# The first stage's list schedule with other durations and finer pieces, and each engine's repeated waits left out

**Trace summary.** The page is one execution under the profiler, slowest core; times in us unless marked ns, Lnnn a source line. Parts: engine busy times, 40 slices in busy tenths (PEclk is TensorE's granted clock), DMA queues, the critical chain, the costliest instruction groups (busy, mean ns, idle before and its releaser), DMA issues.

```text
span 3337.8 us, 85336 instructions; the slowest of 8 cores (3315.8 to 3337.8 us)
## 1 busy us (share of the span) xinstructions
PE 3130.4 (94%) x32636; PEld 1844.0 (55%) x32636; DVE 984.6 (29%) x1682; ACT 1888.8 (57%) x2341; POOL 862.4 (26%) x803
## 2 busy tenths in 40 slices
PE   4799999999799989999999999979999999999998
PEld 2444444445355545555555555456767676767665
DVE  2554444446213122221321213432212121212121
ACT  1365555564799989999999999212222222222221
POOL 2644444422012111120221202232222222222222
PEclk9899999999899999999999999999999999999999
DMA  9444324311514143241431413271111111111110
GB/s 179 127 99 94 73 74 93 79 50 67 186 32 103 48 94 74 52 104 40 98 82 42 104 40 93 96 258 58 58 39 58 39 58 39 58 39 58 39 58 26
DMA packets 104192, 259.21 MB, mean 78 GB/s; under 512 B 10368, under 2 KB 51584, under 8 KB 97664
## 3 DMA queue, kind: packets, MB, share of 16 engines
q1 hardware_dynamic: 87216, 207.61, 18.9%
q0 software_dynamic: 16592, 46.14, 9.3%
HBM read 221.19 MB, written 103.83 MB: 97 GB/s over the span
## 4 chain that ended last, share of the span: by engine, by line
PE 82%; ACT 7%; issue 4%; DVE 2%; DMA 2%; POOL 1%; ACTq 0%; POOLq 0%; DVEq 0%; SPq 0%; another core or an unknown queue 0%
PE PS L2083 32%; PE PS L1702 31%; PE PS L1043 17%; ACT P L1803 4%; ACT PT L1209 2%; DMA wB<-w_kvq 1%; DMA W<-W2d 1%; PE PS L1154 1%; DVE hT L1271 1%; PE PS L1694 1%; ACT tg L1814 0%; ACT LR L1218 0%; ACT LR L1217 0%; PE PS L1740 0%; DVE mm L1826 0%
## 5 line engine op out<-in xcount | busy, mean ns | idle before, releaser
L1803 ACT ACTIVATE P<-PS 128x1024 bf16<-128x1024 f32 x1152 | 1108.9, 1031 | 58.0 <-PE PS L1702 39.3
L2083 PE MATMUL PS<-h,W 128*128 128x256 bf16 x5120 | 562.5, 273 | 2.8 <-DVE hm L1852 1.4
L2083 PE MATMUL PS<-W,UT 128*128 128x512 bf16 x2560 | 557.3, 380 | 6.6 <-DMA W<-W2d 6.6
L2083 PEld LDWEIGHTS PS<-h,W 128*128 128x128 bf16 x5120 | 500.7, 98 | 65.6 <-issue 3.7
L2139 ACT ACTIVATE rl<-PS 128x512 f32<-128x512 f32 x320 | 190.9, 597 | 561.0 <-PE PS L2083 524.0
L1209 ACT ACTIVATE PT<-PS 128x1024 bf16<-128x1024 f32 (+3 forms) x400 | 330.8, 842 | 301.5 <-PE PS L1043 299.0
L1702 PE MATMUL PS<-QT,KTA 64*128 64x512 bf16 x2304 | 450.6, 384 | 29.1 <-ACT P L1803 22.1
L2083 PEld LDWEIGHTS PS<-W,UT 128*128 128x128 bf16 x2560 | 250.7, 98 | 305.7 <-issue 9.0
L1702 PEld LDWEIGHTS PS<-VA,P 128*128 128x128 bf16 x9216 | 311.9, 98 | 174.7 <-issue 174.5
L1702 PE MATMUL PS<-VA,P 128*128 128x65 bf16 x9216 | 374.2, 194 | 15.2 <-issue 10.6
L1702 PE MATMUL PS<-h,wG 64*128 64x512 bf16 x2560 | 354.3, 377 | 5.8 <-issue 3.7
(11 more groups left out here) (149 smaller groups left out, 3441.0 us busy)
## 6 DMA issues: line engine op xcount, KB each, us to landing
X<-x SPq DMA_DIRECT2D x40, 512.0 KB, 4.8
x<-X SPq DMA_DIRECT2D x20, 1024.0 KB, 6.7
xr<-xs SPq DMA_DIRECT2D x32, 512.0 KB, 9.5
ys<-x SPq DMA_DIRECT2D x32, 512.0 KB, 3.2
xt<-xs SPq DMA_DIRECT2D x30, 512.0 KB, 4.5
HT<-hT SPq DMA_DIRECT2D x10, 1024.0 KB, 5.5
h<-HT SPq DMA_DIRECT2D x10, 1024.0 KB, 5.0
HT<-hm SPq DMA_DIRECT2D x10, 1024.0 KB, 3.9
```

The lines of the kernel that those rows point to most:

```text
L1803: e.activation(out=P2[u % N_P2][:, :, :].rearrange("p h q -> p (h q)"), in_=pair2(b), func=AF.Exp, scale=0.125).then_inc(exp2, 1)
L2083: return e.matmul(out, lhsT=l, rhs=r, start=first, stop=last, skip_group_check=True)
```

**Timings so far.**

| | before |
|---|---|
| median of 3 runs | 3348.68 us |
| the profiled execution's own time | 3339.31 us |
| its span on the slowest core | 3337.8 us |
| TensorE matmul busy | 3130.4 us (94%) |
| ScalarE busy | 1888.8 us (57%) |
| VectorE busy | 984.6 us (29%) |
| GpSimd busy | 862.4 us (26%) |

**Task.**

```python
h = rmsnorm(x, n1) * (1 + sc1) + sh1
aq, ak, av, bq, bk, bv, ga, gb = split(h @ w_in)      # aq, ak get a per-head RMSNorm and 2-D rotary
a_o = attention(aq, concat(ctx_ak, ak), concat(ctx_av, av))          # all keys, 8 heads on 2 kv heads
b_o = neighbourhood_attention(bq, bk, bv, ctx_bk, ctx_bv, nat_bias)  # 8 x 16 window plus context
m = sigmoid(ga) * (a_o @ w_br_a) + sigmoid(gb) * (b_o @ w_br_b)
x = x + g1 * (m @ w_out)
h2 = rmsnorm(x, n2) * (1 + sc2) + sh2
y = rmsnorm(x + g2 * (square(relu(h2 @ w1)) @ w2), final_g)
```

**Change tried.**

`Order1` takes over the time walk that `Order2` had: after a job its engine is free at once, its result a tail later, and a reader sees it another latency later. Job durations in `Order1` are set anew. A projection group is cut into 16 pieces of one pair of matmuls instead of 8 of two, and the wait between halves is modelled with 0.25 us instead of 0.35. Every engine gets a `Waits` object that keeps the highest value already waited for on each semaphore and leaves out a wait that asks for no more; every `e.wait_ge` in the three stages becomes `wt.wait_ge`. The order of `Order2` is still made with its own durations.

```diff
+class Waits:
+    def __init__(self, e):
+        self.e, self.seen = e, {}
+    def wait_ge(self, s, value):
+        if self.seen.get(s.name, 0) < value:
+            self.seen[s.name] = value
+            self.e.wait_ge(s, value)
...
 class Order:
-    LAT = 0.25
+    LAT = 0.15
+    PE_LAT = 0.33
+    TAIL = {"act": 0.1, "dve": 0.085, "pool": 0.05}
...
+    def lat(self, d):
+        return self.done[d] + (self.PE_LAT if d[0] in self.PE_EVENTS else self.LAT)
...
-                end = t + j[1]
-                self.free[engine] = end
+                self.free[engine] = t + j[1]
+                end = t + j[1] + self.TAIL[engine]
...
-FIRST_COST = {"M": 1.2, "CX": 0.8, "T": 1.1, "QT": 0.8}
+FIRST_COST = {"M": 0.62, "CX": 0.8, "T": 1.1, "QT": 0.8}
...
 class Order1(Order):
+    PE_EVENTS = ("M", "CX", "T", "QT", "BK", "BQ", "VQ", "KV", "BT", "S", "V")
+    HALF = 0.25
...
# durations of jobs, before -> after: XN 2.6 -> 2.3, N 1.25 -> 1.15, Q1 1.5 -> 1.22, Q2 1.8 -> 1.5,
# QP 2.0 -> 2.85, Q2B 1.7 -> 1.66, Q3 1.55 -> 2.15 (1.5 at both ends), FM 1.4 -> 1.45,
# Q4 0.85 -> 0.74 (1.1 -> 0.95), FL 1.7 -> 1.88, evictions M 0.4 -> 0.3, T 2.2 -> 1.85,
# QT 1.3 -> 0.95, VQ 1.4 -> 1.25 (2.1 -> 1.85), KV 1.3 -> 0.9 (1.2), BT 1.4 -> 1.25, others 1.25 -> 1.15
...
-            if second is not None and now >= s_end + 0.35:
+            if second is not None and now >= s_end + self.HALF:
...
-            if opened and now >= v_end + 0.35:
+            if opened and now >= v_end + self.HALF:
...
-        self.job("act", ("E", n, self.s_buf), 0.12 + 2 * w * 0.000833, deps, 0, ("E", n), self.s_buf)
+        self.job("act", ("E", n, self.s_buf), 0.055 + 2 * w * 0.000833, deps, 0, ("E", n), self.s_buf)
...
-        n_pieces = 1 if kind in WHOLE else 8
+        n_pieces = 1 if kind in WHOLE else 16
...
-        if n_pieces > 1 and self.piece == 4 and self.half_at + 0.35 > now:
+        if n_pieces > 1 and self.piece == 8 and self.half_at + self.HALF > now:
...
-                    phase = piece // 4
-                    if piece == 4:
-                        e.wait_ge(fill_half1, halves)
+                    phase, m = piece // 8, piece % 8
+                    if piece == 8:
+                        wt.wait_ge(fill_half1, halves)
                     h = hT[i % 2]
-                    for m in range(2 * piece % 8, 2 * piece % 8 + 2):
...
             def tensor_program(e):
-                p1_pe(e)
-                p2_pe(e)
-                p3_pe(e)
+                wt = Waits(e)
+                p1_pe(e, wt)
+                p2_pe(e, wt)
+                p3_pe(e, wt)
```

More of the change, by code:

```diff
@@ L119, in run @@
                     if all(d in self.done for d in j[2]):
-                        ready = max([self.done[d] + self.LAT for d in j[2]] + [0.0])
+                        ready = max([self.lat(d) for d in j[2]] + [0.0])
                         t = max(ready, self.free[engine])
@@ L293, in known @@
             return False
-        return all(self.done[d] + self.LAT <= self.now for d in deps)
+        return all(self.lat(d) <= self.now for d in deps)
     def group_ready(self, g):
@@ L472, in piece_of_group @@
         self.piece += 1
-        if self.piece == 4:
+        if self.piece == 8:
             self.half_at = now
@@ L480, in piece_of_group @@
         if kind == "M":
-            cost = 0.4
+            cost = 0.3
             if 8 <= x < 23:
@@ L486, in piece_of_group @@
         elif kind == "T":
-            cost = 2.2
+            cost = 1.85
         elif kind == "QT":
-            cost = 1.3
+            cost = 0.95
         elif kind == "VQ":
-            cost = 1.4 if i < 8 else 2.1
+            cost = 1.25 if i < 8 else 1.85
             if 4 * i + x >= 2:
@@ L498, in piece_of_group @@
         elif kind == "BT":
-            cost = 1.4
+            cost = 1.25
         else:
-            cost = 1.25
+            cost = 1.15
         self.job("dve", ("EV", g, self.fill), cost, deps, 0, ("EV", g), self.fill)
@@ L558, in __init__ @@
         self.least, self.urgent, self.third, self.room = least, urgent, third, room
[L560 to L588, removed]
     def after(self, j, end):
@@ L1034, in free1, with p1_pe @@
             if was[0] == "S":
-                e.wait_ge(exp_done, was[1] + 1)
+                wt.wait_ge(exp_done, was[1] + 1)
             elif was[0] == "A":
-                e.wait_ge(fin_mul, 2 * was[1] + 2)
+                wt.wait_ge(fin_mul, 2 * was[1] + 2)
             else:
-                e.wait_ge(evicted, was[1] + 1)
-        def p1_pe(e):
+                wt.wait_ge(evicted, was[1] + 1)
+        def p1_pe(e, wt):
             def mm(out, l, r, first, last):
                 return e.matmul(out, lhsT=l, rhs=r, start=first, stop=last, skip_group_check=True)
-            e.wait_ge(ones_set, 4)
+            wt.wait_ge(ones_set, 4)
             halves = 0
@@ L1179, in p1_pe @@
-                    if piece == 7:
+                    for half in range(2):
+                        o = half if phase == 0 else 1 - half
+                        rows = slice(64 * half, 64 * half + 64)
+                        n = 512
+                        if kind in ("BK", "BQ"):
+                            j = 2 * x + o
+                            l, r = wB[rows, 0 if kind == "BK" else 2, m, j * 128:(j + 1) * 128], h[rows, m, :]
+                        elif kind == "VQ":
+                            l = h[rows, m, x * 128:(x + 1) * 128]
+                            r = wA[rows, m, 0:512] if o else wB[rows, 1, m, :]
+                        elif kind == "BT":
+                            t = 2 * x + o
+                            l, r = h[rows, m, t * 128:(t + 1) * 128], wB[rows, 0, m, :]
+                        else:
+                            t = 2 * x + o
+                            l, r, n = h[rows, m, t * 128:(t + 1) * 128], wA[rows, m, 512:768], 256
+                        ins = mm(bank(2 * b + o, n), l, r, phase == 0 and m == 0, phase == 1 and m == 7)
@@ L1180, in p1_pe @@
+                    if piece == 15:
                         ins.then_inc(fill_done, 1)
-                    elif piece == 3:
+                    elif piece == 7:
                         ins.then_inc(fill_half1, 1)
@@ L1381, in p1_dve @@
                     if i < 8:
-                        e.wait_ge(q_add, n + 1)
+                        wt.wait_ge(q_add, n + 1)
                     else:
-                        e.wait_ge(q_gain, n + 1)
-                    e.wait_ge(q_rstd, n + 1)
+                        wt.wait_ge(q_gain, n + 1)
+                    wt.wait_ge(q_rstd, n + 1)
                     if n >= 2:
-                        e.wait_ge(fill_done, gidx[("QT", (n - 2) // 4, (n - 2) % 4 // 2)] + 1)
+                        wt.wait_ge(fill_done, gidx[("QT", (n - 2) // 4, (n - 2) % 4 // 2)] + 1)
                     if i >= 8:
@@ L1573, in p1_sp @@
                     if st[1] == 0:
-                        e.wait_ge(w_copy, 16 * N_COPY)
-                        e.wait_ge(evicted, len(groups))
-                        e.wait_ge(fill_done, len(groups))
-                        e.wait_ge(xn_ready, 40)
-                        e.wait_ge(qt_st, 16 * 8)
+                        wt.wait_ge(w_copy, 16 * N_COPY)
+                        wt.wait_ge(evicted, len(groups))
+                        wt.wait_ge(fill_done, len(groups))
+                        wt.wait_ge(xn_ready, 40)
+                        wt.wait_ge(qt_st, 16 * 8)
                         for k in range(2):
-                            e.wait_ge(ht_st[k], 16 * 5)
-                    ahead(e, st[1])
+                            wt.wait_ge(ht_st[k], 16 * 5)
+                    ahead(e, wt, st[1])
             n_ao = len(pair_units)
-            e.wait_ge(ht_st[0], 16 * 5)
-            e.wait_ge(ht_st[1], 16 * 5)
-            e.wait_ge(qt_st, 16 * 8)
+            wt.wait_ge(ht_st[0], 16 * 5)
+            wt.wait_ge(ht_st[1], 16 * 5)
+            wt.wait_ge(qt_st, 16 * 8)
             for k in range(2):
-                e.wait_ge(ao_st[k], 16 * (n_ao // 2))
-                e.wait_ge(stg_st[k], 16 * (len(stg_n) // 2))
-                e.wait_ge(skn_st[k], 16 * 4)
-                e.wait_ge(svn_st[k], 16 * 4)
-            e.wait_ge(gmod_st, 128)
+                wt.wait_ge(ao_st[k], 16 * (n_ao // 2))
+                wt.wait_ge(stg_st[k], 16 * (len(stg_n) // 2))
+                wt.wait_ge(skn_st[k], 16 * 4)
+                wt.wait_ge(svn_st[k], 16 * 4)
+            wt.wait_ge(gmod_st, 128)
             e.drain().then_inc(end_sp, 1)
@@ L1649, in build, with start2 @@
         pow_set = sem("pow_set")
-        def start2(e):
-            e.wait_ge(end_pe, 1)
-            e.wait_ge(end_act, 1)
-            e.wait_ge(end_dve, 1)
-            e.wait_ge(end_pool, 1)
-            e.wait_ge(end_sp, 1)
+        def start2(e, wt):
+            wt.wait_ge(end_pe, 1)
+            wt.wait_ge(end_act, 1)
+            wt.wait_ge(end_dve, 1)
+            wt.wait_ge(end_pool, 1)
```

(194 more changed lines are left out.)

351 lines of the change are left out of this document (174 added, 177 removed).

**Forecast.** The first stage was taken as bound by TensorE's order and handoffs, the second by nearly full TensorE and ScalarE. Gains of 27, 3 and 5 us sum to 35 of 3348.7 us: 3314 us, range 3272 to 3350 us.

**After the run.** Faster: a run takes 1.5% less time than it did.

The kernel after took 3292.19 us (median, 3290.03 for its profiled execution) against 3348.18 us for the kernel before in the same series, 56 us less. The ratio is 0.985 (95% interval 0.981 to 0.989), which is 51 us. Executions in which one die of the chip ran at a lower clock are left out of every ratio and range of times here, and where a profiled one had such a die, its means are over the four cores of the other die (4 to 7 for the run waits_only, 0 to 3 for old_dur16).

What follows compares the result with a forecast made beforehand.

Steps and rivals of the forecast that it cites:

- I take half of the 55 us: 27 us: First stage: the new list fills half of about 55 us of TensorE's idle time in waits and issue, 27 us.
- The step that priced the waits: Repeated waits: each costs ScalarE about 0.02 us and 0.04 us of issue; ScalarE is not the first stage's limit.
- In the second stage mostly new values, not repeats: about 5 us: Second stage: waits on TensorE's and ScalarE's paths are mostly new values, so about 5 us come back.
- The third stage has few repeats and stays: Third stage: few repeated waits, so its time stays.
- The 3 us for the drain of short groups under a finer mix: First stage: a finer mix overlaps the drain of short groups, counted as busy, 3 us more, without its own row.
- The rival, 3365 us by wrong durations: First stage: wrong durations double TensorE's waits for VectorE and GpSimd, about 3365 us; no chance of its own given.

Runs made afterwards that it cites:

- waits_only: The kernel before with its own lists (old durations, 8 pieces) and only the repeated waits left out: ratio 0.988, 3295.1 to 3309.5 us.
- old_dur16: The kernel after with old durations, latencies and half wait of 0.35 us in the first stage's list, 16 pieces, repeats left out: ratio 0.987.

**Why the prediction was right in its range and wrong in its reasons.**

The measured 3292.2 us lie within the predicted 3272 to 3350 us, and "within 2%" held. The gain was 56 us by the medians (51 us by the ratio) where 35 were forecast. That the time fell within the range is luck in part: 27 of the 35 us stood for the new list, which by itself gains nothing, and the waits that made most of the gain in stage 1 had no term in the sum.

- **The main cause is TensorE's repeated waits.** With the order of work as before and only the repeats left out, on all engines, the ratio was 0.988, about 39 of the 51 us. The new lists with all waits kept gave 1.0025, no gain. Leaving out the repeats on TensorE in the first stage alone gave 0.993, about 24 us. A wait that follows another on TensorE starts 0.106 us after it (median of 689) even when its semaphore is long past; 1626 such repeats in stage 1 and 1469 in stage 2 are gone. Most lie under matmuls still running, so the 1626 gave back 27.3 us, 0.017 us each.
- **The step that failed first: "I take half of the 55 us: 27 us" for the list.** It took TensorE's recorded waits for other engines as the pool from which a better list draws. The largest, for the exponentials, hardly moved (31.6 to 30.9 us), though stage 1 became 41.5 us shorter. The pool lay in holes under the modelled ends of the matmuls: over 150 to 840 us TensorE was busy 633 us before and 634 us with only the repeats left out, for 6740 and 6984 matmuls. The Trainium skill's page "Perfetto Trace Analysis", in "Per-engine timelines", says of TensorE that the profiler estimates the end of an instruction; this case's trace agrees, with holes of 0.22 us ahead of score steps for which the timeline gives no idle time.
- **The step that priced the waits: 0.02 us and 0.04 us of issue on ScalarE, which is not the limit in the first stage, and so no term there.** The price was read on the wrong engine. ScalarE's waits are recorded with 17 ns, TensorE's with 51, and TensorE's follow each other at 106 ns. The same page of the Trainium skill says under "Sequencer-only Instruction (DRAIN, etc)" that the profiler reports only the execution of such an instruction, not the wait nor what follows; the 51 recorded of 106 ns agree with that.
- **"In the second stage mostly new values, not repeats: about 5 us".** No row gave the 5 us. On TensorE 1469 of 3233 were repeats. With the old lists and all repeats left out the stage took 1197.1 us, and 1209.2 before: 12 us shorter, in the kernel after 8.5 us. With the repeats left out on TensorE in stage 1 only it stayed 1212.9 us long. The clock can be at most 2 to 3 us of these differences. The share of repeats could have been read from the code: a score step and a value step wait for the same exponential's semaphore in turn.
- **The third stage has few repeats and stays: right.** From the last exponential of stage 2 to the end it took 1235.4 us before, 1236.8 after.
- **The 3 us for the drain of short groups under a finer mix** are shown by no run. What the list gives, once the repeats are gone, is 11 us in stage 1 (853.2 to 842.5 us), and 16 pieces alone, new durations alone, or both give the same. In the kernel after up to 4.6 of these 11 us may be TensorE's clock, which stood at its half level for 14.3 us instead of 23.5. The total times of the kernel after and of the one with the repeats alone left out (0.985 and 0.988) have intervals that overlap, so this part rests on the first exponential of stage 2.
- **The rival, 3365 us by wrong durations,** did not come. With all waits kept the new list, with its 16 pieces, is slower by 0.25%, but the durations do not do it: with 8 pieces, the new durations and all waits kept the ratio was 0.9986.

The parts don't add. At the last exponential of stage 2 the new list costs 0.6 us with all waits kept (2093.3 to 2093.9 us, in the fastest of that kernel's executions), and saves 7.1 us with the repeats left out (2050.3 to 2043.2 us). Why the list helps only once the waits are gone is open. So is why, with all waits kept, 16 pieces start stage 2 8.5 us later than 8 do. At its end, in one execution of each, they were no longer behind (2093.9 and 2095.6 us), but over all executions the ratios are 1.0025 and 0.9986.

**What to carry to other kernels.**

A wait that is surely satisfied was not free on TensorE: 27 us for 1626 of them in the first stage. In code that builds its streams by a program, remember the highest value waited for on each semaphore and leave out the rest. Do this before a list schedule is tuned, as the list's gain appeared here only with the waits gone. And judge a stretch of TensorE by the matmuls done in it, or by the distance from one start to the next, since in one stretch of 690 us busy time stayed the same while 3.6% more matmuls were done. Look at the granted clock of a stage too before its whole gain is put down to the change.

**What the runs showed of the hardware.**

Every semaphore wait was recorded with 51 ns on TensorE, 21 on VectorE and 17 on ScalarE and GpSimd, the repeats among them. On TensorE two in a row started 106 ns apart (median of 689). In one score step behind two pairs of projection matmuls of 512 columns, the queue reached its first wait 0.086 us after the start of the last pair. Over the score steps behind two such pairs or more, between 150 and 840 us of one core, one wait left the next start at 0.20 us after the last projection matmul, no later than the 0.21 us from pair to pair; two waits made it 0.24 us and three 0.44 us (medians of 15, 12 and 24 steps).
